# Setup loads reordered: position table behind the first modulation piece, rope tables, constant matrices and carried state behind the fourth

## The edit

SyncE waits for the first modulation piece before it issues the load of `ctab`, and for the fourth before it issues the rope tables and, behind them in the same queue, the carried state. The load of `cmat` moves from ScalarE's queue, where it had no wait, to SyncE's, between the rope tables and the carried state. Bytes, consumers and arithmetic are the same.

```diff
@@ -597,12 +597,15 @@
             q = Lane(e)
             for kc in range(8):
                 e.dma_start(out=xT[:, kc, 0:1024], in_=xT_d[kc * 128:(kc + 1) * 128, 0:1024]).then_inc(*tick(f"ld_x0{kc // 7}", kc, by=16))
+            q.wait_ge(*at(f"w{slot_of[0]}", 0))
             e.dma_start(out=ctab[:], in_=ctab_d).then_inc(*tick("ld_tab", 0, by=16))
+            q.wait_ge(*at(f"w{slot_of[3]}", 3))
             for l, g, seg0, nseg in both:
                 B, nch = bufs[g], nseg * 2
                 gt0, ntok = seg0 * SEGT, nseg * SEGT
                 if (l, g) == (0, 0):
                     sp_rope(q, e, l)
+                    e.dma_start(out=cmat[:], in_=cmat_d[:, 0:5, :]).then_inc(*tick("ld_c", "cmat", by=16))
                 elif g == 0:
                     q.wait_ge(*at("pe_dn", l - 1, 1, 7))
                 sp_ret_in(q, e, l, g, B.ret, seg0, nseg)
@@ -1696,7 +1699,6 @@
             e.dma_start(out=s0lru[:], in_=s0lru_d).then_inc(*tick("ld_c", "s0", by=16))
             e.dma_start(out=pkf[:], in_=pkf_d).then_inc(*tick("ld_c", "pkf", by=16))
             e.dma_start(out=ind[:], in_=ind_d).then_inc(*tick("ld_c", "ind", by=16))
-            e.dma_start(out=cmat[:], in_=cmat_d[:, 0:5, :]).then_inc(*tick("ld_c", "cmat", by=16))
             q.wait_ge(*at("ld_cT"))
```

## The computation

```python
def trunk_layer(x, mod, states, p, pos):
    sh1, sc1, g1, sh2, sc2, g2 = jnp.split(mod[:, None, :].astype(x.dtype), 6, axis=-1)
    h = rmsnorm(x, p['norm1_g']) * (1.0 + sc1) + sh1
    mix, new_states = mixer(h, states, p, pos)
    x = x + g1 * mix
    h = rmsnorm(x, p['norm2_g']) * (1.0 + sc2) + sh2
    x = x + g2 * conv_ffn(h, p)
    return x, new_states
...
        mod_lat = jax.nn.silu(c) @ w_ada[l] + b_ada[l]
```

## The kernel as it stood

| | us |
|---|---|
| measured, median of 3 runs | 1698.9 (1693.87 to 1698.98) |
| the profiled execution's own time | 1691.85 |
| its span, slowest core | 1690.3 |
| spans of the eight cores | 1673.5 to 1690.3 |
| TensorE busy | 1387.9 (82%) |
| VectorE busy | 1128.5 (67%) |
| ScalarE busy | 986.6 (58%) |
| GpSimd busy | 415.1 (25%) |

### Profiler output for the unedited kernel

The page is one execution under the profiler, slowest core; times in us unless marked ns, Lnnn a source line. Parts: engine busy times, 40 slices in busy tenths (PEclk is TensorE's granted clock), DMA queues, the critical chain, the costliest instruction groups (busy, mean ns, idle before and its releaser), DMA issues.

```text
span 1690.3 us, 31160 instructions; the slowest of 8 cores (1673.5 to 1690.3 us)
## 1 busy us (share of the span) xinstructions
PE 1387.9 (82%) x10866; PEld 955.1 (57%) x10866; DVE 1128.5 (67%) x1742; ACT 986.6 (58%) x1670; POOL 415.1 (25%) x463
## 2 busy tenths in 40 slices
PE   2677755689999988689998775668999998868997
PEld 0345543458887554448744444455888754544873
DVE  3696578658886346548868748775788635663864
ACT  4475764666665556546665676566666554654662
POOL 2251013003433201214433301400334320021440
PEclk9798976899999989799999998689999998979999
DMA  9751245472233531789763113648223353128966
GB/s 217 121 108 31 54 76 113 79 147 51 51 60 75 93 58 18 149 141 177 129 109 73 35 29 76 138 76 150 50 52 60 62 92 70 20 55 127 174 117 193
DMA packets 37305, 156.60 MB, mean 93 GB/s; under 512 B 5792, under 2 KB 9120, under 8 KB 27424
## 3 DMA queue, kind: packets, MB, share of 16 engines
q0 software_dynamic: 23184, 130.65, 44.8%
q1 hardware_dynamic: 12960, 23.23, 4.1%
q10 hardware_dynamic: 1008, 0.73, 0.2%
HBM read 271.84 MB, written 13.39 MB: 169 GB/s over the span
## 4 chain that ended last, share of the span: by engine, by line
PE 59%; DVE 13%; issue 10%; ACT 10%; DMA 6%; POOL 1%; DVEq 1%; ACTq 0%; SPq 0%; POOLq 0%
PE psd L1255 28%; PE psd L664 10%; DMA wbuf<-wpk 5%; PE psd L1222 3%; PE psd L864 3%; DVE cacc L1984 2%; PE psd L821 2%; ACT Wd L1638 2%; ACT Sbf L1440 1%; PE psd L1071 1%; DVE Sst L2119 1%; PE psd L874 1%; DMA xT<-xT 1%; PE psd L714 1%; DVE Am L1875 1%
## 5 line engine op out<-in xcount | busy, mean ns | idle before, releaser
L1255 PE MATMUL psd<-h2T,wbuf 128*128 128x258 bf16 x4224 | 474.7, 274 | 9.4 <-DVE h2T L1944 8.3
L1255 PEld LDWEIGHTS psd<-h2T,wbuf 128*128 128x128 bf16 x4224 | 411.6, 98 | 72.7 <-issue 11.2
L1739 ACT ACTIVATE uacc<-psd,pk 128x512 f32<-128x512 f32 x264 | 205.0, 777 | 183.2 <-PE psd L1255 183.0
L544 POOL DMA_DIRECT2D wbuf<-wpk x156 | 85.6, 552 | 688.0 <-PE psd L1159 155.1
L2396 POOL TENSOR_TENSOR actT<-uacc,uacc 128x512 bf16<-128x512 f32 x132 | 167.7, 1271 | 312.6 <-ACT uacc L1729 310.4
L664 PE MATMUL psd<-actT,wbuf 128*128 128x512 bf16 x1056 | 236.7, 382 | 3.9 <-DVE xT L2209 3.2
L2285 DVE SCALAR_TENSOR_TENSOR uacc<-psd,pk,uacc 128x512 f32<-128x512 f32 x264 | 198.2, 751 | 56.2 <-ACT uacc L1739 42.4
L2287 DVE SCALAR_TENSOR_TENSOR uacc<-psd,pk,uacc 128x512 f32<-128x512 f32 x264 | 198.2, 751 | 27.5
L2209 DVE SCALAR_TENSOR_TENSOR xT<-psd,modT,xT 128x512 f32<-128x512 f32 (+1 forms) x112 | 74.5, 670 | 165.9 <-PE psd L664 108.3
L664 PEld LDWEIGHTS psd<-actT,wbuf 128*128 128x128 bf16 x1056 | 103.7, 99 | 127.2 <-issue 9.6
L1984 DVE SCALAR_TENSOR_TENSOR cacc<-psd,pk,cacc 128x512 f32<-128x512 f32 x126 | 92.9, 748 | 18.1 <-ACT cacc L1519 9.0
(11 more groups left out here) (270 smaller groups left out, 2202.9 us busy)
## 6 DMA issues: line engine op xcount, KB each, us to landing
wbuf<-wpk POOLq DMA_DIRECT2D x76, 1024.0 KB, 14.1
wbuf<-wpk POOLq DMA_DIRECT2D x32, 704.0 KB, 9.5
wbuf<-wpk POOLq DMA_DIRECT2D x24, 768.0 KB, 8.1
yT<-yo SPq DMA_DIRECT2D x24, 256.0 KB, 2.2
o_ssd<-Sst SPq DMA_DIRECT2D x12, 384.0 KB, 4.7
xT<-xT SPq DMA_DIRECT2D x8, 512.0 KB, 11.3
wbuf<-wpk POOLq DMA_DIRECT2D x8, 512.0 KB, 8.9
wbuf<-wpk POOLq DMA_DIRECT2D x16, 256.0 KB, 8.2
```

What stands on the lines that cost most here:

```text
L544: e.dma_start(out=wbuf[s][:, 0:nk * ncols], in_=wpk_d[pl][:, off:off + nk * ncols]).then_inc(*tick(f"w{s}", i, by=16))
L1255: ins = e.matmul(out=pair(pd[u % 4])[:, s2, 0:258], lhsT=wv[:, kc, j * 128:(j + 1) * 128], rhs=B.h2T[:, kc, 2 * p + s2, :], start=(kc == 0 ...
L1739: e.activation(out=ua[:], in_=pair(pd[u % 4])[:, :, 1:257], func=AF.Identity, scale=pk[:, l, wc:wc + 1], bias=pk[:, l, wb:wb + 1]).then_in ...
```

## A guess before measuring

Where the change acts, DMA was taken as the bound, its 16 engines full from 3 to about 69 us. The 3.4 us gain mostly uncashed, waiting for cmat gave 1698.9 + 4, about 1703; predicted 1702.5 us, range 1694.5 to 1708.

## Measured

The kernel needs nearly the same time, 0.49% more.

| | before | after |
|---|---|---|
| measured, median of 6 runs | 1696.91 us | 1705.01 us (1702.54 to 1708.74) |
| the profiled execution's own time | 1691.85 | 1705.83 |
| spans of the eight cores | 1673.5 to 1690.3 | 1685.3 to 1704.3 |
| median of those spans | 1684.8 | 1696.7 |

The ratio is 1.0049, 95% interval 1.0033 to 1.0066: the change makes the kernel slower, by 8.3 us at that ratio.

What follows compares the result with a forecast made beforehand.

Steps and rivals of the forecast that it cites:

- loads beside the weight stream are slow: SyncE's queue while weights stream: a load gets a small share, read from the 192 KB state taking 25.6 us to landing.
- `cmat`, at the end of the line, holds VectorE: Before VectorE's halo scaling, at 63.71 before: cmat, asked for at 50, lands near 66 to 69 and VectorE waits.
- the fourth piece 3.4 us earlier, the first near 28: Modulation pieces: 512 + 320 + 192 KB fewer ahead, at roughly 300 GB/s, land the fourth near 49.6, the first near 28.
- the table only takes back the gain: Before hT: position table lands near 38 to 40, hT starts about as before, near 49 to 51; 3.4 us mostly not cashed.
- nothing gives it back: After the halo scaling: VectorE's row-by-row work sets the path next, so the about +4 us stays in the total.
- The strongest way to the other side: DMA queues share engines evenly, cmat lands by 58, hT's end moves with the fourth piece: 3.4 us saved, 1695.5 us.

## Afterwards

### Why the prediction was right in its direction, and which steps of it missed

The forecast was 1702.5 us, about 4 us slower. Measured were 1705.01, at a ratio of 1.0049 (1.0033 to 1.0066), 8.3 us slower. The time came out nearer than the difference: the forecast stood on a median before of 1698.9, which with more runs became 1696.91. And the largest of its chances, 0.48, was given to a change within 0.3%; what came, slower by over 0.3%, had 0.38.

The main cause is that the position table and the constant matrices, which VectorE needs before it can go on, land late, because once the weights stream such a load advances about one packet per weight packet. Which loads matter shows when they are made late one by one. The stage is here VectorE's retention stage, which starts with its first reduction (63.7 us before, median over the cores); the core's span is the median over the eight cores and then over the runs:

| late loads | ratio of times to before | start of the stage, us later | core's span, us longer |
|---|---|---|---|
| table alone | 1.0056 | 7.0 | 8.5 |
| rope tables, matrices, state | 1.0046 | 6.7 | 7.3 |
| table, rope tables, state | 1.0059 | 7.5 | 8.5 |
| rope tables and state | 0.9992 | -0.1 | -1.7 |
| rope tables, matrices, state, with the matrices first in line | 0.9981 | -0.4 | -1.5 |

The changed kernel, with all of them late, has the ratio 1.0049 and starts the stage 11.4 us later. The ratios alone cannot rank the slower variants, since their intervals overlap; the starts of the stage do.

- **Right: loads beside the weight stream are slow; but the row that it was read from is a narrow one.** It was read from one load, the 192 KB of carried state, which before landed 8 us behind the table. That was the tail of a few packets: from 26 us on SyncE's queue had only 8 left, and they went at one per us until 34 us. In that time 159 weight packets passed on the 16 DMA engines, about ten on each, so the tail has the pace of turns on a single engine. In the view of before from 26 to 54 us (packets, MB, share):

```profile
q0 software_dynamic: 624, 4.41, 99.3%
...
q1 hardware_dynamic: 8, 0.01, 0.1%
```

  After, the whole table was in that position. It took 15.9 us for 642 KB, some 4 us until its first packet and then turns: 120 packets beside 127 of the weights from 34 to 42 us. The Trainium skill's page "DMA: Bandwidth & Descriptors", section "Queues, rings and completion order", says that each DMA engine goes round the queues that have work, a packet at a time, and gives a packet as typically 9 to 17 descriptors. The trace agrees in the turns, by the equal counts, but what the profile counts as a packet is about one row (144 for the 128 rows of the table), and so the turns seen here are of single rows. Loading the same table in twice as many packets took 20.2 us.
- **Right in kind, wrong in size: `cmat`, at the end of the line, holds VectorE.** It was put at 66 to 69 us, and the whole +4 us rest on that. It landed at 54.14 + 19.1 = 73.2: asked for 4 us later than forecast, as the fourth piece was late, and 19.1 us in the line. From that landing to the first reduction 2.0 us passed, where before VectorE went from the halo scaling to the reduction in 0.4. With the table early and `cmat` ahead of the rope tables it landed in 11.4 us and the ratio was 0.9981 (0.9954 to 1.0007).
- **Wrong: the fourth piece 3.4 us earlier, the first near 28.** The step took every moved byte for a byte taken from ahead of the pieces. The median use of the first piece went from 33.6 to 31.15, that of the fourth from 52.7 to 55.0 us. Two things are in this. First, the moved loads had cost the pieces little before, because table and rope tables flowed between the end of x and the first weight bytes: DMA share 0.96 to 1.03 from 18 to 24 us, against 0.43 to 0.68 after. With only rope tables and state taken away (704 KB) the fourth piece came 0.1 us earlier, with the matrices taken away too (1,024 KB) 1.0 and 1.8 us earlier in the two variants that did so with the table early, a third to a half of the 3.4. Second, the table now runs between the pieces: from the first to the fourth use it takes 23.9 us. It takes 20.3 us with the same loads late but the table early, so the table costs the pieces about 3.5 us for its 642 KB, where 2.1 us would follow from the 300 GB/s of the x load. Before, the stretch was 19.1 us.
- **Wrong in size: the table only takes back the gain.** It was put at 38 to 40 us, with hT starting as before, near 49 to 51. It came at 45.46 on the slowest core, and from there to hT it was 12.1 us and not 10: hT started at 57.54. So the late table is a cause of its own and not a break-even: it alone moves the stage by 7.0 us. In the changed kernel, where the wait for `cmat` ends last, it acts through the fourth piece, behind which `cmat` is asked for. That is the term missing in the forecast of +4.
- **Right: nothing gives it back.** In the table above, the median core's span grows by as much as the stage starts late, within 2 us. For the changed kernel the profiled executions give 11.9 us (1684.8 to 1696.7) for the 11.4. The measured 8.3 is less; it compares the slowest cores alone. Which core is slowest changes from run to run (core 7 of the kernel before has spans from 1670.9 to 1694.5 us), so single cores are not to be compared.

The strongest way to the other side was that the queues share evenly, so that `cmat` lands by 58 and 3.4 us are saved. They did share evenly, but in packets: `cmat` landed at 73, and the piece did not move forward.

The clock adds nothing that the spans show beyond the late start. The granted TensorE clock is 0.50, its lower level of 1.2 GHz, from 40 to 60 us in both kernels, while TensorE has little to do in that stretch (4.3 us of work before, 2.6 after); from 60 to 80 us its mean is 0.95 before and 0.67 after, as the projections of hT start later. No run holds the clock and moves the loads, so its part in the late start is argued and not shown.

### What to carry to other kernels

In this kernel a load that was put beside a stream of large transfers paid for itself in packets more than in bytes, and its price was the wait of whoever needs it: before moving one, count its packets per engine and those ahead of it in its queue, and set the landing against the first use, not against the end of the stage. Look whether the load stands in a gap between the last byte of one bulk load and the first byte of the next: taking 704 KB of rope tables and state out of the start brought the weights only 0.1 us forward. If loads must be late, order them by first use.

### What the runs showed that I had not expected

- The span of the table's VectorE work shrank when it was late. Before, the last four small products of it ran beside a GpSimd memset (31.96 to 34.64 us) and took 2211 to 2580 ns each, from start to an end shortly after that of the memset; together they held VectorE for 2.61 us. After, with GpSimd idle, all four together took 0.62 us. Kernel before, then after:

```profile
L1809 DVE TENSOR_SCALAR rend<-retla,ctab x4: 2211/2396/2580, 32.1 to 32.5; 128x6 f32<-128x6 f32 x4
```

```profile
52.76 0.62 DVE L1811 TENSOR_SCALAR rend<-retla,ctab 128x6 f32<-128x6 f32 x4
```

  The Trainium skill's page "SBUF — State Buffer", section "SBUF: two separate sides", says that VectorE in some modes and GpSimd take one pair of ports under an exclusive lock for a whole instruction. The trace agrees with such a wait: where the table came early the products ended with the memset, and where it came late, long after the memset, they took 0.62 us. No run here took the memset away.
- Equal packet counts are not equal bytes: from 36 to 40 us the weight queue (66 packets) moved 0.23 + 0.23 MB and the table's (65 packets) 0.18 + 0.15, and its packets took 65 to 75% of the engines' time against 27 to 29%.
- Why the table beside the weights cost the pieces some 3.5 us, more than its bytes would need at the rate of x (2.1 us), and why a load asked for while the weights stream shows no packet for its first 3 to 4 us, stays open.
